# Another order of gather requests on the GpSimd engine in a mixture-of-experts layer

## The diff under test

POOL's list of one round is built in another order. All keys and values are the same, and so are the waits before each; with 8 keys and 8 values the list is now K K K K V V V V K K V V V V K K. The special case of the first round that gathers both (four values ahead of all keys) goes; its extra wait before a group of values stays. Rounds 0 to 7 keep their order.

```diff
                 c.wait()
-                moves = []
-                for i, m in enumerate(groups):
-                    moves += [("value", i, m, t) for t in range(4)]
+                values = [("value", i, m, t) for i, m in enumerate(groups) for t in range(4)]
                 at_switch = mode == "both" and isinstance(r, int) and r == FIRST
-                values = moves[4:] if at_switch else moves
-                moves = moves[0:4] if at_switch else []
-                for j, n in enumerate(keys):
-                    moves.append(("key", j, n, 0))
-                    if len(keys) == len(values) or j % 3 != 2:
-                        moves += values[0:1]
-                        del values[0:1]
-                moves += values
+                moves = [("key", j, n, 0) for j, n in enumerate(keys)]
+                if groups:
+                    moves = moves[0:4] + values[0:4] + moves[4:6] + values[4:8] + moves[6:8]
                 for what, j, n, t in moves:
```

## The computation

```python
def one_chunk(args):
    x_c, e_c, g_c = args
    act = jax.nn.gelu(jnp.einsum('cd,ced->ce', x_c, u[e_c]), approximate=False)
    return jnp.einsum('ce,ced->cd', g_c * act, v[e_c])
```

## The kernel as it stood

| | |
|---|---|
| Median of 3 runs | 3501.01 us |
| Profiled execution | 3505.72 us, span 3503.9 us |
| PE busy | 3116.4 us (89%) |
| DVE busy | 2668.3 us (76%) |
| POOL busy | 1911.6 us (55%) |
| ACT busy | 1044.1 us (30%) |
| DMA | 1131.15 MB, mean 323 GB/s |
| Gathers of values, L2648 (448 requests) | 573.9 us busy, mean 1281 ns |
| Gathers of keys, L2637 (416 requests) | 466.3 us busy, mean 1121 ns |

### Its profile

The page is one execution under the profiler, slowest core; times in us unless marked ns, Lnnn a source line. Parts: engine busy times, 40 slices in busy tenths (PEclk is TensorE's granted clock), DMA queues, the critical chain, the costliest instruction groups (busy, mean ns, idle before and its releaser), DMA issues.

```text
span 3503.9 us, 46376 instructions
## 1 busy us (share of the span) xinstructions
PE 3116.4 (89%) x15031; PEld 2047.2 (58%) x15031; DVE 2668.3 (76%) x5959; ACT 1044.1 (30%) x1886; POOL 1911.6 (55%) x1674
## 2 busy tenths in 40 slices
PE   6879999599899997677799999999899999999996
PEld 4647346466454443466455666666666666666664
DVE  2328788798577998798897777777777777777878
ACT  4731244366121110587111222222222222222222
POOL 0000467454344566453686666666667666666772
PEclk9989999799999998899899999999999999999998
DMA  9432788775866889699999999999999999999997
GB/s 334 159 128 73 242 274 260 213 231 196 334 239 239 294 296 323 238 382 380 404 384 361 383 393 395 403 392 379 380 383 400 412 383 385 372 402 378 404 380 303
DMA packets 374297, 1131.15 MB, mean 323 GB/s; under 512 B 32968, under 2 KB 99784, under 8 KB 374016
## 3 DMA queue, kind: packets, MB, share of 16 engines
q0 software_dynamic: 221184, 805.40, 61.0%
q1 hardware_dynamic: 144464, 316.41, 24.3%
q10 hardware_dynamic: 8496, 7.44, 0.6%
HBM read 1075.93 MB, written 53.19 MB: 322 GB/s over the span
## 4 chain that ended last, share of the span: by engine, by line
PE 14%; issue 10%; DMA 9%; DVE 8%; POOL 7%; another core or an unknown queue 3%; ACT 0%; POOLq 0%; DVEq 0%; SPq 0%; ACTq 0%
PE exp_a_ps L2492 6%; DMA edge_row<-in_u_rows,edge_id_and_dot 6%; POOL exp_value_row L2648 5%; PE exp_o_ps L2520 4%; PE exp_o_ps L2525 2%; DVE edge_row L2702 2%; DMA exp_value_row<-in_v_rows,exp_v_id 2%; POOL edge_row L2637 2%; PE exp_v_ps L2476 1%; DVE keep_acc L2781 1%; DVE exp_v_lo L2666 1%; DMA edge_row<-in_v_rows,edge_id_and_dot 1%; DVE exp_hidden L2757 1%; DVE exp_u_lo L2666 0%
## 5 line engine op out<-in xcount | busy, mean ns | idle before, releaser
L403 POOL DMA_INDIRECT ahead_row<-in_u_rows,keep_tables x256 | 341.5, 1334 | 657.7 <-POOLq L102 367.0
L2648 POOL DMA_INDIRECT exp_value_row<-in_v_rows,exp_v_id x448 | 573.9, 1281 | 157.0 <-issue 136.6
L2637 POOL DMA_INDIRECT edge_row<-in_u_rows,edge_id_and_dot x416 | 466.3, 1121 | 316.3 <-DVE edge_id_and_dot L2702 135.9
L2492 PE MATMUL exp_a_ps<-exp_xT_hi,exp_u_hi 128*128 128x512 f32 x1024 | 410.8, 401 | 15.2 <-DVE exp_u_lo L2666 8.1
L2492 PE MATMUL exp_a_ps<-exp_xT_lo,exp_u_hi 128*128 128x512 f32 x1024 | 400.9, 391 | 1.6 <-issue 1.6
L2492 PE MATMUL exp_a_ps<-exp_xT_hi,exp_u_lo 128*128 128x512 f32 x1024 | 400.7, 391 | 0.2 <-issue 0.2
L2702 DVE CUSTOM_DVE_ANT_0 edge_row<-edge_row,keep_tables 128x1024 f32<-128x1024 f32 x256 | 312.9, 1222 | 107.7 <-DMA edge_row<-in_u_rows,edge_id_and_dot 104.7
L413 DVE CUSTOM_DVE_ANT_0 ahead_row<-ahead_row,ahead_x 128x1024 f32<-128x1024 f32 x256 | 305.7, 1220 | 82.3 <-DMA ahead_row<-in_u_rows,keep_tables 81.8
L2520 PE MATMUL exp_o_ps<-exp_v_hi,exp_w_hi 128*128 128x512 f32 x896 | 295.8, 412 | 67.5 <-DVE keep_acc L2781 57.4
L2781 DVE TENSOR_TENSOR keep_acc<-exp_o_ps,keep_acc 128x1024 f32<-128x1024 f32 x250 | 303.4, 1218 | 62.6 <-PE exp_o_ps L2520 37.2
L2520 PE MATMUL exp_o_ps<-exp_v_lo,exp_w_hi 128*128 128x512 f32 x896 | 288.2, 403 | 0.0
(11 more groups left out here) (434 smaller groups left out, 5803.5 us busy)
## 6 DMA issues: line engine op xcount, KB each, us to landing
edge_u_raw<-in_uT SPq DMA_DIRECT2D x126, 512.0 KB
exp_v_raw<-in_v_rows SPq DMA_DIRECT2D x112, 512.0 KB
exp_g_raw<-scratch_g SPq DMA_DIRECT2D x64, 512.0 KB
scratch_g<-place_grid SPq DMA_DIRECT2D x3, 8192.0 KB
proj_ctx_mod_slab<-in_w_mod SPq DMA_DIRECT2D x8, 2048.0 KB, 13.4
heads_early_room<-in_w_in SPq DMA_DIRECT2D x10, 1024.0 KB, 10.7
mod_slab<-in_w_mod SPq DMA_DIRECT2D x4, 2048.0 KB, 20.3
queries_slab<-in_w_q SPq DMA_DIRECT2D x4, 2048.0 KB, 33.8
```

Source lines behind the costliest of these rows:

```text
L403: nc.gpsimd.indirect_dma_start(out=ahead.row[:, n % KEY_RING, :], out_offset=None, in_=io["u_rows"], in_offset=bass.IndirectOffsetOnAxis(a ...
L2492: mm = nc.tensor.matmul(a_ps[e][:, :], u[part][:, e, k, :], xT[xp][:, k, :], start=(k == 0 and part == 0 and xp == 0), stop=(k == KD - 1 a ...
L2637: nc.gpsimd.indirect_dma_start(out=row, out_offset=None, in_=io["u_rows"] if mode != "last" else io["v_rows"].rearrange("a b n -> (a b) n" ...
L2648: nc.gpsimd.indirect_dma_start(out=value_row[:, 4 * (j % 2) + t, :], out_offset=None, in_=io["v_rows"].rearrange("a b n -> (a b) n"), in_o ...
```

## Timing with the edit

The kernel now needs 2.9% more time.

The kernel became slower: 3603.85 us (median of 9 runs, 3590.27 to 3621.76) against 3501.72 us (10 runs, 3489.2 to 3509.98). The ratio is 1.029, with a 95% interval of 1.0267 to 1.0313, and the difference is 102 us. The profiled execution's span is 3598.6 us, where before it was 3503.9 us.

What follows compares the result with a forecast made beforehand. DMA engines reading full but hiding about 5%, and TensorE's 94 to 96% busy share, limited recovery to roughly 60 us over 56 rounds. A quarter, 15 us, off 3501.72 us gave 3486 us, range 3448 to 3525.

Steps and rivals of the forecast that it cites:

- the values would go into POOL's gap: Second four values of a round fill POOL's 4.35 and 6.20 us waits; next round's first keys leave some 5 us earlier.
- the first key's wait would go: At VectorE's first dot product of a round, the 2.36 us wait for its row should seldom occur.
- a quarter of the 60 us: Expected gain over the 56 gathering rounds: 15 us, about 0.3 us a round.
- the 60 us: Full recovery over 56 rounds from faster transfers, roughly 60 us; TensorE's busy share caps it at about the same.
- the two stretches: 200 us stretches of the gathering rounds, with TensorE busy 185 to 193 us, read as 94 to 96%.
- The strongest way to the other side: Six keys across the round's border on four buffers hold values back: 0.6 us a round, 34 us, 3535 us; slower: chance 0.32.

## Looking back

### Why the prediction was wrong

**The main cause.** The last six requests of a round went from K V K V V V to V V V V K K (K is a key row, V a value row). The seventh key, whose buffer is free at that moment, is now asked for behind four values. With the old order of these six put back and the rest of the change kept, the kernel took 3528.97 us where the kernel before took 3522.13 us (ratio 1.0016, 0.9997 to 1.0036); with the rest put back and these six as changed it took 3636.29 us (ratio 1.0321). In most rounds the request left POOL 4.9 or 6.6 us after its buffer came free, where it was 0.7 us before. Its row also took longer to land, 9.7 us after the request and not 6.8 us (medians of the last completion that the trace records). Before, the row had lain ready for some 2.5 us when VectorE came to it; now VectorE stood idle 2.89 us a round in front of the seventh dot product.

**That the values would go into POOL's gap was right.** POOL's idle time ahead of the seventh key fell from 1.91 to 0.30 us a round. The prediction took this gap for time to be had. It was a key's turn that came the moment its buffer was free, and the four values put into it pushed back the one request of the round that could least wait.

**That the first key's wait would go was right as well.** The mean idle time ahead of the first dot product went from 2.89 us to 0.00, and the first keys left some 4 us sooner. But the prediction counted this wait as lost time to be regained, and did not follow the other keys to their dot products. The same 2.89 us came back at the seventh key. VectorE's waits for gathered keys even fell a little, from 169.5 to 150.3 us between 1865 and 3400 us, while the kernel lost 102 us.

**The step that failed: "I expect a quarter of the 60 us to come back".** It rests on the idea that a request moved earlier helps and one moved later has slack: the seventh key's being asked for four requests later was put at nothing. It cost 1.66 us a round, 93 us over 56 rounds. A wait at the seventh key is dearer than one at the first, in two ways that the runs tell apart.

- What stands behind it on VectorE: two sums without which TensorE can't reuse its accumulators. TensorE's wait for these sums rose from 56.0 to 128.4 us.
- What stands behind it on POOL: its dot product frees the buffer that the third key of the next round waits for, and all of POOL's later requests wait with it (3.44 us a round, before 0.30). From that third key POOL has twelve requests to work through to the next seventh key, where it had six before. Worked out from the timeline: 18.1 us (median) from the third key's request to the seventh's, and 11.8 us from there to the next third key's; before they were 10.2 and 17.2 us. The two add up to about a round in any kernel. What shows that they now set the round is that no room is left at the third key: in all 39 rounds it was asked for 0.7 us after its buffer came free, where before that buffer had been free for 6.2 us (median).

Neither is the whole. With both sums moved ahead of the late keys the kernel still took 3618.03 us against 3494.88 us; with only eight requests between the third and the seventh key, and the sums left behind, 3545.12 us against 3492.65 us. With both at once it took 3448.56 us, 44 us less than the kernel before, though values 5 to 8 still stand ahead of keys 7 and 8. The sums moved alone in the kernel before changed nothing that can be measured (ratio 1.0023, 0.9989 to 1.0057). So a gain of this kind was in reach, about three quarters of the 60 us that the prediction took as the ceiling. Whether it comes from the values in POOL's gap isn't shown: the kernel with the same first ten requests, the sums moved and the last six as before was not run.

**The sums of the prediction were rough as well.** A round of 28 us that could take 26.6 us gives 1.4 us a round, 78 us over 56 rounds, and not roughly 60. TensorE was busy for 93 to 96% of the two stretches, not 94 to 96%. And no row stands behind the quarter of the 60 us: it was a guess.

**The strongest way to the other side was the right direction with the wrong handle, and too small.** The prediction named six keys in a row on four buffers, short queues and 0.6 us a round, 34 us in all. POOL does stand at the third and the fourth key, 3.44 and 1.60 us a round where it was 0.30 us at each, and the transfers fell from 390 to 368 GB/s. But the round grew by 1.66 us, and a list with only three keys in a row and the same last six requests was no faster (ratio 1.0321). What counts is not how many keys follow one another, but how long the seventh is held back, and how many requests lie between the key that its dot product frees and the next seventh key.

**How long a row takes to land was not in the sum at all.** In the kernel before, the last recorded completion of a key's row came 6.6 to 8.0 us after its request (medians of the eight keys; the trace lacks some completions, so these are if anything too short), though one transfer of 0.52 MB takes only 1.3 us of all engines at 414 GB/s. After the change it was 4.9 us for the fourth key of a round, for which POOL had just waited, and 9.7 us for the seventh, which follows a row of requests without a pause. That fits a row waiting for the transfers ahead of it, but no run varied this alone. The Trainium skill, page "DMA: Bandwidth & Descriptors", section "Anatomy of one DMA — SWDGE (gpsimd) path", fits a single request with 2.0 us plus bytes over 436 GB/s, which would be an estimate of 3.2 us for this size. The trace is above it in each of these medians.

### What to carry to other kernels

Where one engine works through a list of requests on few buffers, write down for each request when its buffer comes free, when its data is wanted, and what stands behind its use on every engine; an idle gap ahead of a request that has just become possible is not free room. Count the requests between a use that frees a buffer and the next request whose data leads to that same use: that many requests, plus the landing under load, must fit well into one round. And judge a wait by what is held up behind it, not by its length: first move what other engines need ahead of it, then shorten the loop, and test the two together, as each alone may show little.

### What the runs showed of the hardware that was not expected

TensorE's stops cost twice. In the kernel after, the windows around a late key read (start and end, us, busy time of PE, PEld, DVE, ACT and POOL, granted clock, DMA share, GB/s):

```profile
2730.00:2740.00 10.00, 7.59 (x41) 4.79 (x39) 5.00 (x9) 2.18 (x3) 5.38 (x6) 1.00 1.03 415
2740.00:2750.00 10.00, 7.77 (x24) 5.99 (x24) 6.91 (x9) 0.21 (x1) 5.35 (x6) 0.66 0.85 310
```

The granted clock is 1.00 (2.4 GHz) while TensorE idles for a quarter of the first stretch, and 0.66 in the next, so it was at the lower of its two levels, 1.2 GHz, for part of it. Over 1200 us of rounds the mean clock is 0.95 after, 0.99 before and 1.00 in the fastest kernel. The three groups of 896 matmuls for the sums took 310.1 + 302.1 + 297.9 = 910 us after, and 870.7 us before: 39 us more for the same work. How much of that lies on the path isn't shown.

The DMA engines' share hides room. It reads 0.99 at 390 GB/s in the kernel before and 1.02 at 408 GB/s in the fastest kernel of this study (eight requests from the third to the seventh key, both sums first), over the same 1200 us; so 5% more bytes went through engines that already read as full.
